# A weight buffer of its own for the first four overflow tiles of a mixture of experts, with direct weights and the first x tile sent earlier

### What does this kernel compute?

```python
merged = gates[:, :, 0] * (pool_out @ w_pu[i]) + gates[:, :, 1] * (attn_out @ w_au[i])
x = layer_norm(DEEPNORM_ALPHA * x + merged @ w_o[i], ln1_g[i], ln1_b[i])
moe_out = hierarchical_moe(x, ...)      # top-1 of 4 groups, then top-2 of its 8 experts
ple = jax.nn.sigmoid(x @ w_pg[i]) * (p[i] @ w_pp[i])
x = layer_norm(DEEPNORM_ALPHA * x + moe_out + ple, ln2_g[i], ln2_b[i])
# hierarchical_moe, for each expert of 1024 x 512:
h = jax.nn.silu(xt @ w_eg[g, e]) * (xt @ w_eu[g, e])
y = y + (h @ w_ed[g, e]) * combine[:, g, e, None]
```

### What was edited?

The weights now lie in DRAM as two tensors, gate with up and down by itself, so that the two parts of an overflow tile are sent apart. The overflow tiles of turns 4, 12, 20 and 28 have one of the two buffers for themselves: the first is fetched before turn 0, each later one when the tile before it is done, seven turns before its own turn. All other overflow tiles share the other buffer: gate and up are sent when the gate and up matmuls of the overflow tile one turn earlier are done, down when that tile's rows have left PSUM. Of a direct expert, up is sent three turns ahead and no longer two, down two turns ahead and no longer one. Tile 0 of x has a buffer of its own and is loaded during attention; tiles 1 to 4 are sent when the gates are done, with the router's weights, now laid out by partition, between tiles 1 and 2. The casts are waited for in groups of six experts, no longer five.

```diff
-    wr_d = din("wr", [D, 36])
+    wr_d = din("wr", [128, 8 * 36])
-    we_d = din("w_e", [NEXP * 128, 3 * 4096])
+    wgu_d = din("w_gu", [NEXP * 128, 2 * 4096])
+    wed_d = din("w_ed", [NEXP * 128, 4096])
...
-        xr = [R(46 + 4 * j, 4) for j in range(4)]
+        xr = [R(186, 4)] + [R(46 + 4 * (i % 4), 4) for i in range(NT - 1)]
...
-        w_o_all = [R(110, 24, BF16), R(14, 24, BF16)]
+        w_o_gu, w_o_d = R(110, 16, BF16), R(126, 8, BF16)
+        w_first_gu, w_first_d = R(14, 16, BF16), R(30, 8, BF16)
...
+        FIRST4 = [n for n in range(NOV) if over(n) < 4]
+        nREST = [sum(over(m) >= 4 for m in range(n + 1)) for n in range(NOV)]
+        def w_over(n):
+            return w_o[over(n) < 4]
+        def sent(n, sem_):
+            return (d_first, 32 * (FIRST4.index(n) + 1)) if over(n) < 4 else (sem_, 16 * nREST[n])
...
+            sp.wait_ge(s_grp, NG)
+            sp.dma_start(out=xr[0], in_=x_d[0:128, :]).then_inc(d_xr[0], 16)
...
             sp.wait_ge(s_mg, len(GATES))
-            sp.dma_start(out=wr_sb, in_=wr_d.rearrange("(k p) n -> p k n", p=128)).then_inc(d_wr, 16)
-            for i in range(4):
+            sp.wait_ge(d_xr[0], 16)
+            load_x(1)
+            sp.dma_start(out=wr_sb.rearrange("p k n -> p (k n)"), in_=wr_d).then_inc(d_wr, 16)
+            for i in range(2, 5):
                 load_x(i)
             for i in range(NT + LAG):
-                if i + 4 < NT:
+                if 1 <= i < NT - 4:
                     sp.wait_ge(s_nrm, i + 1)
                     load_x(i + 4)
...
-                        pe.wait_ge(d_wo2[n % 2], 16 * (n // 2 + 1))
+                        pe.wait_ge(*sent(n, d_ogu))
...
+                else:
+                    pe.wait_ge(*sent(n, d_od))
...
-            def fetch(n):
-                o = over(n)
-                pool.indirect_dma_start(out=w_o_all[n % 2], out_offset=None, in_=we_d, in_offset=bass.IndirectOffsetOnAxis(ap=widx[:, o:o + 1], axis=0),
-                                        bounds_check=last_w, oob_is_err=False).then_inc(d_wo2[n % 2], 16)
+            def weights(n, to, w_d, arrived):
+                pool.indirect_dma_start(out=to, out_offset=None, in_=w_d, in_offset=bass.IndirectOffsetOnAxis(ap=widx[:, over(n):over(n) + 1], axis=0),
+                                        bounds_check=last_w, oob_is_err=False).then_inc(arrived, 16)
+            def fetch_gu(n):
+                weights(n, w_o_gu, wgu_d, d_ogu)
+            def fetch_d(n):
+                weights(n, w_o_d, wed_d, d_od)
+            def fetch_first(n):
+                weights(n, w_first_gu, wgu_d, d_first)
+                weights(n, w_first_d, wed_d, d_first)
...
-            fetch(0)
-            fetch(1)
+            fetch_gu(0)
+            fetch_d(0)
+            fetch_first(FIRST4[0])
...
                     rows_out(TOFS + over(n - 1), y_o[(n - 1) % 2], d_yo[(n - 1) % 2])
-                    if n + 1 < NOV:
-                        fetch(n + 1)
-
-                for m, load in enumerate((load_gate, load_up, load_down)):
-                    e = n + 3 - m
-                    if 3 <= e < NEXP and e not in EARLY:
-                        pool.wait_ge(s_u, 4 * n + 2)
-                        load(e)
+                    if n < NOV and n not in FIRST4:
+                        fetch_d(n)
+                    if n - 1 in FIRST4[:-1]:
+                        fetch_first(FIRST4[FIRST4.index(n - 1) + 1])
+                if n + 3 < NEXP and n + 3 not in EARLY:
+                    pool.wait_ge(s_u, 4 * n + 2)
+                    load_gate(n + 3)
+                    load_up(n + 3)
+                if 3 <= n + 2 < NEXP and n + 2 not in EARLY:
+                    load_down(n + 2)
                 if n + 4 < NOV:
                     pool.wait_ge(s_tr, 2 * n + 2)
                     over_rows(n + 4)
+                if n + 1 < NOV and n + 1 not in FIRST4:
+                    pool.wait_ge(s_u, 4 * n + 4)
+                    fetch_gu(n + 1)
```

More of the change, by code:

```diff
@@ L272, in build @@
         d_sc = sem("d_sc")
-        d_cexp = [sem("d_cexp%d" % j) for j in range(-(-len(EARLY) // 5))]
+        d_cexp = [sem("d_cexp%d" % j) for j in range(-(-len(EARLY) // 6))]
         d_hgu = [sem("d_hgu%d" % j) for j in range(3)]
@@ L280, in build @@
         d_xo = [sem("d_xo%d" % j) for j in range(4)]
-        d_wo2 = [sem("d_wo2%d" % j) for j in range(2)]
+        d_first = sem("d_first")
+        d_ogu = sem("d_ogu")
+        d_od = sem("d_od")
         d_yb = [sem("d_yb%d" % j) for j in range(2)]
@@ L398, in _ @@
             sp.wait_ge(s_mg, len(GATES))
-            sp.dma_start(out=wr_sb, in_=wr_d.rearrange("(k p) n -> p k n", p=128)).then_inc(d_wr, 16)
             def load_x(i):
-                sp.dma_start(out=xr[i % 4], in_=x_d[i * 128:(i + 1) * 128, :]).then_inc(d_xr[i % 4], 16)
-            for i in range(4):
+                sp.dma_start(out=xr[i], in_=x_d[i * 128:(i + 1) * 128, :]).then_inc(d_xr[i % 4], 16)
+            sp.wait_ge(d_xr[0], 16)
+            load_x(1)
+            sp.dma_start(out=wr_sb.rearrange("p k n -> p (k n)"), in_=wr_d).then_inc(d_wr, 16)
+            for i in range(2, 5):
                 load_x(i)
             for i in range(NT + LAG):
-                if i + 4 < NT:
+                if 1 <= i < NT - 4:
                     sp.wait_ge(s_nrm, i + 1)
@@ L428, in _ @@
                 if e + 3 in EARLY:
-                    j = EARLY.index(e + 3) // 5
-                    sp.wait_ge(d_cexp[j], 16 * 3 * len(EARLY[5 * j:5 * j + 5]))
+                    j = EARLY.index(e + 3) // 6
+                    sp.wait_ge(d_cexp[j], 16 * 3 * len(EARLY[6 * j:6 * j + 6]))
                     sp.wait_ge(s_u, 4 * e + 2)
@@ L654, in gate_up @@
                 pe.wait_ge(s_xtd2, s + 1)
-                wg, wu, wd = w_b[n % 3] if base(s) else w_o[n % 2]
+                wg, wu, wd = w_b[n % 3] if base(s) else w_over(n)
                 for d2 in range(2):
@@ L678, in down @@
                     pe.wait_ge((d_hd if n in EARLY else d_wd)[n % 3], 16 * nLOAD[n])
-                wd = (w_b[n % 3] if base(s) else w_o[n % 2])[2]
+                else:
+                    pe.wait_ge(*sent(n, d_od))
+                wd = (w_b[n % 3] if base(s) else w_over(n))[2]
                 for m, (a, b) in enumerate(chunks_of(s)):
@@ L797, in _ @@
                         act.wait_ge(d_acc[i % NX1], 16 * (i // NX1))
-                    act.activation(out=x1bs[i % NX1], in_=xr[i % 4], func=AF.Identity, scale=st[:, 2:3], bias=st[:, 3:4]).then_inc(s_nrm, 1)
+                    act.activation(out=x1bs[i % NX1], in_=xr[i], func=AF.Identity, scale=st[:, 2:3], bias=st[:, 3:4]).then_inc(s_nrm, 1)
                 if LAG <= it < NT:
@@ L990, in _ @@
                     dve.wait_ge(s_y, i + 1)
-                    dve.scalar_tensor_tensor(out=xr[i % 4], in0=xr[i % 4], scalar=ALPHA, in1=ps[:, 0:1024], op0=ALU.mult, op1=ALU.add).then_inc(s_r, 1)
+                    dve.scalar_tensor_tensor(out=xr[i], in0=xr[i], scalar=ALPHA, in1=ps[:, 0:1024], op0=ALU.mult, op1=ALU.add).then_inc(s_r, 1)
                     dve.wait_ge(s_r, i + 1)
-                    dve.bn_stats(out=bnst[i % 2][:, 0:6], in_=xr[i % 4][:, 0:512]).then_inc(s_bn, 1)
-                    dve.bn_stats(out=bnst[i % 2][:, 6:12], in_=xr[i % 4][:, 512:1024]).then_inc(s_bn, 1)
+                    dve.bn_stats(out=bnst[i % 2][:, 0:6], in_=xr[i][:, 0:512]).then_inc(s_bn, 1)
+                    dve.bn_stats(out=bnst[i % 2][:, 6:12], in_=xr[i][:, 512:1024]).then_inc(s_bn, 1)
                     dve.wait_ge(s_bn, 2 * i + 2)
@@ L1142, in _ @@
                 dve.wait_ge(d_acc[j], 16 * ((NT - j + NX1 - 1) // NX1))
-            dve.memset(w_o_all[0], 0.0).then_inc(s_w0, 1)
+            dve.memset(R(110, 24, BF16), 0.0).then_inc(s_w0, 1)
             rows_d(0)
@@ L1194, in cast_next @@
                     rows = slice(EARLY[n] * 128, (EARLY[n] + 1) * 128)
-                    pool.dma_start(out=h_w[m][rows, :], in_=we_d[rows, m * 4096:(m + 1) * 4096]).then_inc(d_cexp[n // 5], 16)
+                    pool.dma_start(out=h_w[m][rows, :], in_=wgu_d[rows, m * 4096:(m + 1) * 4096] if m < 2 else wed_d[rows, :]).then_inc(d_cexp[n // 6], 16)
                     ncast[0] += 1
@@ L1277, in load_gate @@
             def load_gate(e):
-                pool.dma_start(out=flat(w_b[e % 3][0]), in_=we_d[e * 128:(e + 1) * 128, 0 * 4096:1 * 4096]).then_inc(d_wgu[e % 3], 16)
+                pool.dma_start(out=flat(w_b[e % 3][0]), in_=wgu_d[e * 128:(e + 1) * 128, 0 * 4096:1 * 4096]).then_inc(d_wgu[e % 3], 16)
             def load_up(e):
-                pool.dma_start(out=flat(w_b[e % 3][1]), in_=we_d[e * 128:(e + 1) * 128, 1 * 4096:2 * 4096]).then_inc(d_wgu[e % 3], 16)
+                pool.dma_start(out=flat(w_b[e % 3][1]), in_=wgu_d[e * 128:(e + 1) * 128, 1 * 4096:2 * 4096]).then_inc(d_wgu[e % 3], 16)
             def load_down(e):
```

(16 more changed lines are left out.)

### What did one profiled run look like?

How to read it: one execution, slowest core, us unless ns; L and a number is a source line. 1 busy time by engine, 2 the same in 40 slices (tenths; PEclk the granted TensorE clock), 3 DMA queues, 4 the chain that set the end, 5 groups by cost and what they waited for, 6 DMA issues and landing times.

```text
span 1802.1 us, 29877 instructions; the slowest of 8 cores (1761.0 to 1802.1 us)
## 1 busy us (share of the span) xinstructions
PE 1428.0 (79%) x9734; PEld 834.1 (46%) x9843; DVE 590.6 (33%) x1100; ACT 750.2 (42%) x1164; POOL 552.3 (31%) x599
## 2 busy tenths in 40 slices
PE   5997777677777799984969623699769979989797
PEld 2433333333333344432535413577657767767342
DVE  0642222222222222224757661233212222222166
ACT  1336888888889812212434301133212222222122
POOL 5332111111111022223534358544324434341100
PEclk9999999999999999997989765799878878877788
DMA  9999999999999999994999663878887996795874
GB/s 147 131 111 118 137 111 111 111 111 109 110 111 111 109 110 159 116 123 111 155 135 234 127 122 84 234 240 235 242 232 221 256 289 221 233 254 191 294 241 164
DMA packets 74547, 300.26 MB, mean 167 GB/s; under 512 B 23704, under 2 KB 28568, under 8 KB 49696
## 3 DMA queue, kind: packets, MB, share of 16 engines
q0 software_dynamic: 43840, 155.96, 62.6%
q1 hardware_dynamic: 30560, 142.38, 23.9%
HBM read 576.34 MB, written 141.20 MB: 398 GB/s over the span
## 4 chain that ended last, share of the span: by engine, by line
PE 55%; ACT 16%; DMA 10%; issue 8%; DVE 5%; POOL 3%; another core or an unknown queue 1%; ACTq 0%; DVEq 0%; SPq 0%; POOLq 0%
PE ps L685 9%; PE ps L665 6%; PE ps L671 6%; PE ps L555 6%; ACT arena L765 6%; ACT arena L752 6%; DMA arena<-w_e,arena 6%; PE ps L485 4%; ACT arena L757 4%; PE ps L558 3%; PE ps L570 2%; PE ps L607 2%; PE ps L720 2%; PE ps L721 2%; POOL who L1333 2%
## 5 line engine op out<-in xcount | busy, mean ns | idle before, releaser
L665 PE MATMUL ps<-arena 128*128 128x144 bf16 (+1 forms) x2016 | 162.9, 243 | 65.5 <-DMA arena<-w_e,arena 65.5
L513 PE MATMUL ps<-arena 128*128 128x512 bf16 (+3 forms) x301 | 104.9, 348 | 123.2 <-ACT arena L765 99.0
L685 PE MATMUL ps<-arena 128*72 128x512 bf16 (+1 forms) x729 | 193.1, 414 | 3.6 <-DMA arena<-w_e 1.3
L930 DVE TENSOR_TENSOR arena<-arena 128x1024 bf16<-128x1024 bf16 (+7 forms) x176 | 91.8, 522 | 304.8 <-PE ps L517 239.9
L1296 POOL DMA_INDIRECT youts<-arena x95 | 93.2, 981 | 298.9 <-DVE arena L1138 274.8
L665 PEld LDWEIGHTS ps<-arena 128*128 128x128 bf16 x2016 | 145.0, 108 | 66.4 <-issue 66.3
L757 ACT ACTIVATE arena<-arena 128x128 bf16<-128x128 f32 (+2 forms) x192 | 155.0, 808 | 30.2 <-DVE arena L930 13.6
L671 PE MATMUL ps<-arena 128*128 128x144 bf16 (+1 forms) x2016 | 159.8, 240 | 0.0
L765 ACT ACTIVATE arena<-ps 128x128 bf16<-128x128 f32 (+2 forms) x192 | 145.8, 759 | 26.5 <-PE ps L517 21.9
L752 ACT ACTIVATE arena<-ps 128x128 f32<-128x128 f32 (+2 forms) x192 | 147.7, 769 | 10.3 <-PE ps L501 8.3
L1130 DVE TENSOR_TENSOR arena<-ps,arena 128x288 bf16<-128x288 f32 (+1 forms) x126 | 55.6, 441 | 289.0 <-PE ps L671 289.0
(11 more groups left out here) (192 smaller groups left out, 2172.3 us busy)
## 6 DMA issues: line engine op xcount, KB each, us to landing
weg<-w_e POOLq DMA_DIRECT2D x27, 1024.0 KB, 69.3
weu<-w_e POOLq DMA_DIRECT2D x27, 1024.0 KB, 70.7
wed<-w_e POOLq DMA_DIRECT2D x27, 1024.0 KB, 70.8
arena<-weg SPq DMA_DIRECT2D x27, 1024.0 KB, 8.6
arena<-weu SPq DMA_DIRECT2D x27, 1024.0 KB, 10.9
arena<-wed SPq DMA_DIRECT2D x27, 1024.0 KB, 7.0
arena<-youts SPq DMA_DIRECT2D x32, 512.0 KB, 6.1
arena<-w_e POOLq DMA_DIRECT2D x15, 1024.0 KB, 16.6
```

What stands on the lines that cost most here:

```text
L513: pe.matmul(PBp[:, a:b], lhsT=triU, rhs=sp_u[:, a:b], start=True, stop=False)
L665: ins = pe.matmul(bank(2 + d2)[:, c * rows:(c + 1) * rows], lhsT=wg[:, k, (2 * d2 + c) * 128:(2 * d2 + c + 1) * 128], rhs=XTs[s % 2][:, k, ...
L685: ins = pe.matmul(bank(6 + hh)[0:b - a, :], lhsT=hT[s % 2][:, dc, a:b], rhs=wd[:, dc, hh * 512:(hh + 1) * 512], start=(dc == 0), stop=(dc ...
```

### How long did it take before?

| what | before |
| --- | --- |
| time, median of 3 | 1805.95 us (1800.99 to 1858.84) |
| profiled execution, its own time | 1803.67 us |
| span of its slowest core (core 4) | 1802.1 us, granted clock 0.888 |
| core 1, core 7, core 3 | 1801.6, 1799.3, 1798.1 us; granted clock 0.932, 0.881, 0.931 |
| core 5, the fastest | 1761.0 us, granted clock 0.896 |
| busy on core 4: TensorE, ScalarE, VectorE, GpSimd | 79%, 42%, 33%, 31% |
| core 4 from 1146 to 1690 us, four stretches of turns | DMA engines busy 0.82, 0.86, 0.78, 0.73 |

### Faster or slower?

The edit cost 1.3% of the run time.

The changed kernel is slower, by less than 2%: 1.013 times the time of the kernel before, 95% interval 1.0083 to 1.0178. Timed once more on one chip beside the kernel before it was 1.0087 times as long (1.0041 to 1.0133). About 1757 us had been forecast; the profiled execution took 1823.99 us. In some executions of either kernel one half of the chip runs at a lower granted clock and takes longer, and the ratios here leave those out.

A forecast was written before the change was run, and what follows sets the result against it. In the expert turns TensorE was taken as the busy engine, stopping for overflow weights, with core 1 the limit after the change. 43 + 4 + 6 - 5 = 48 us off 1806 gave about 1757 us, 1733 to 1788 in 8 of 10 cases.

The forecast's parts named there:

- a real tile fetched seven turns ahead is not waited for: Expert turns, first four overflow tiles: fetched seven turns ahead, none can be waited for by a transfer of 27.7 us.
- The gain of some 43 us counted for core 1: Expert turns, core 1: about 43 us of its 46.5 us of gate matmul waits for overflow weights go.
- the step that failed: Expert turns: rows written out queue behind each early fetch for about 28 us; 5 us charged against the gain.
- a transfer with a length, 27.7 us: Expert turns: one overflow weight fetch holds the chain 27.7 us, of which only about a turn is covered.
- a gain of about 60: Expert turns, core 4: about 60 us gained from its 65.5 us of gate matmul waits for overflow weights.
- The strongest other way: Early fetches delay base weights and row stores some 10 us each, second x wait grows; near 1800 us; no separate chance.
- 6 us net: First x tile: first DVE wait goes, 8 us of the output projection's 17.4 counted, second wait takes some back.
- The core that limits: Whole kernel: core 4 gains about 60 and 6 us, core 1 about 43 and 4, so core 1 becomes the limit.
- 43 + 4 + 6 - 5: Core 1: 43 us waits, 4 restarts, 6 first x tile, less 5 for queued rows; 48 us off 1806.

### Why was the prediction wrong?

**The main cause.** The change took all waits off the overflow tiles that carry weights and put larger ones on tiles that carry none. Every turn sends a fetch for its overflow tile on GpSimd's queue, and TensorE waits for its signal even where no row needs the tile and nothing is moved. The early fetch of a real tile stood ahead of that signal: on core 3, the slowest, the empty fetch of turn 6 was sent 2.7 us behind the early fetch's second part and landed 31.8 us later, and the gate matmuls waited 19.0 us for it. With both kernels on one chip the waits on that core were 54.5 us in four turns before and 101.4 us in six after; in the mean of cores 0 to 3 they grew from 44.0 to 81.3 us. Of these 81.3, 46.0 are in turns 6, 14 and 22, each the first behind an early fetch, 21.0 in turn 1, behind the matrices of expert 2 and, on core 3, the first early fetch with weights, and 14.3 in turns 8, 9 and 16, behind direct matrices. With the empty fetches and their waits left out and nothing else changed, no overflow tile waited on any core and the kernel took 0.96 of the time before (0.9321 to 0.9892).

One core shows the cause with the changed kernel as it is. Core 5 has only two tiles with weights: in the changed kernel's second profile GpSimd's queue moves 152.84 MB on it, 155.98 on cores 4 and 6 with three such tiles, and 159.12 on core 7 with four. Its early fetch for turn 12 thus moves nothing, and its gate matmuls of turn 6 hardly wait, while those of its neighbour do (core 4, then core 5; start us, us; idle before it):

```profile
1233.85 1.86 PE L684 MATMUL ps<-arena 128*128 128x128 bf16 x16 [25.76 <-DMA arena<-w_gu,arena]
...
1222.07 1.05 PE L684 MATMUL ps<-arena 128*128 128x128 bf16 x16 [0.64 <-DMA arena<-w_gu,arena]
```

In turns 14 and 22, where the early fetch ahead carries weights, core 5 waits 20.5 and 24.3 us.

**Right: a real tile fetched seven turns ahead is not waited for.** In turns 4, 12, 20 and 28 no core waits after the change. The gain of some 43 us counted for core 1 was there: with both kernels on one chip the waits of those turns had been all of the 44.0 us on cores 0 to 3, and 48.4 of the 79.1 us on cores 4 to 7.

**Wrong, the step that failed: that taking these waits away leaves nothing in their place but 5 us.** The prediction read the fetch as a transfer with a length, 27.7 us, and asked who waits for it. It should have asked who stands behind it. It saw that rows queue behind the early fetch and gave that 5 us; the empty tiles' fetches, one of which follows in every turn, it did not price at all. The lead of these also shrank: on cores 0, 3, 4 and 7 of the two runs on one chip the fetches for turns 6, 14 and 22 were sent 11 to 16 us before use in the kernel before and 6 to 14 us in the changed one. They landed 24 to 33 us after they were sent, so 13 to 26 us were waited for.

**The sign stood in the trace of the kernel before.** All 65.5 us of core 4's waits for overflow weights were read as waits of tiles that carry weights, a gain of about 60. Only 37.0 are, in turns 12, 20 and 28; the other 28.5 are in turns 0, 2 and 10, whose tiles carry nothing (start us, us; idle before it):

```profile
1120.00 1.87 PE L665 MATMUL ps<-arena 128*128 128x128 bf16 x16 [6.40 <-DMA arena<-w_e,arena]
1166.71 1.86 PE L665 MATMUL ps<-arena 128*128 128x128 bf16 x16 [13.01 <-DMA arena<-w_e,arena]
1290.60 1.87 PE L665 MATMUL ps<-arena 128*128 128x128 bf16 x16 [9.05 <-DMA arena<-w_e,arena]
```

So an empty fetch was already waited for up to 13.0 us, and the change put the early fetches ahead of more of them.

The Trainium skill says in "DMA: Bandwidth & Descriptors", section "Queues, rings and completion order", of the queues of SyncE and ScalarE, that on each DMA engine descriptors are consumed in ring order, and of every queue that the engine takes turns between those with work, packet by packet. If the first holds for GpSimd's queue as well, the empty fetch comes after the early one there while SyncE's base weights pass; the traces agree with that: 31.8 us for a fetch of nothing, and no wait for base weights on any core.

**The strongest other way named the right party and, in the main, the wrong victim.** It had the early fetches delay base weights and row stores. Base weights on SyncE's queue were not waited for. Row stores were late once the empty fetches were left out: TensorE then waited 55.0 us on core 0 for ScalarE's evictions, which waited for the stores, so the 5 us charged for them were too few there. In the changed kernel no wait for them shows; that TensorE's standing still for the empty fetch hid them is likely, but not shown.

**The direct matrices.** Gate and up of experts 10 and 18 together, a turn sooner, were taken for free. They stand ahead of the empty fetches of turns 8 and 16, for which TensorE waited 12.8 and 11.8 us on core 3. Sending them one a turn again moved these waits to turns 9 and 17 (10.8 and 11.1 us on core 0), and the sum of waits there was 114.7 us against 111.4.

**The x part: mechanism right, term too small.** 6 us net were counted. On core 3 VectorE's idle time for x fell from 43.4 to 13.3 us between the two kernels on one chip, the start of the experts came 23.6 us sooner in the mean of cores 0 to 3 and 15.6 us on the others. With the x part alone the kernel took 0.9937 of the time before, some 11 us less, though the interval (0.9867 to 1.0007) reaches no change. As the idle time for x fell by 30.1 us in all, the later waits for x took back little.

**The core that limits.** Core 1 was taken for the limit after the change. On one chip it was core 3 in both kernels, with four real tiles against core 1's three. In the first profile these two were only 3.5 us apart (1801.6 and 1798.1 us).

**The sum.** On cores 0 to 3: 37.3 us more waits, 23.6 us earlier start, so 14 us slower by these two; their spans grew by 9.7 us, 0.5%. Forecast had been 48 us faster (43 + 4 + 6 - 5; off 1806 that gives 1758 us, not 1757). The gain was turned into a new wait on the same queue.

### What carries over to other kernels?

Before a long transfer is sent earlier, list everything that the same queue carries behind it until it lands, with each one's lead, and count signals of empty transfers like those of full ones. A wait that moves to another turn gains nothing: sum the waits over all turns, and look at the turns that had none. If a tile may be empty, either do not wait for it, or keep its fetch off the queue that carries the large early one. Only leaving fetch and wait out was tried here, with inputs that have no fifth real tile.

### What did the runs show of the hardware?

- An indirect fetch whose indices are all out of bounds took 31.8 us to signal behind a real one on the same queue; another, that of turn 0 on core 4 of the kernel before, sent right behind gathers of rows, took 7.2 us.
- An empty fetch puts its packets on the queue all the same: GpSimd's queue has 45712 packets in the changed kernel's second profile on cores with two, three and four tiles that carry weights, and only the bytes differ (152.84, 155.98 and 159.12 MB).
- A store of rows behind an early fetch landed after 37.0 us, against 9.1 us for the last one on the same core, with no weights ahead of it.
- In every trace one half of the chip, cores 0 to 3 or 4 to 7, has expert turns of 15 to 17 us where nothing is waited for, the other for the most part 14.0 us, with either kernel and a like granted clock (0.916 to 0.927 and 0.914 to 0.921 in the changed kernel's second profile). An exception are cores 4 and 5 in the first profile of the kernel before, whose later turns are 16.4 us; the granted clock of core 4 is 0.79 there from 1418 to 1690 us. On the half with the long turns VectorE sits idle for signals that the profile ascribes to no engine of the core, 171 to 178 us on each in the changed kernel's second profile, and on the other half not at all. Turns 29 and 30, for which no further base weights are sent, take 14.0 and 13.5 us on all cores of the two runs on one chip. The cause stays open.
